# A hybrid decoder block on eight cores: four down tiles in unsplit fp32, attention sums on four strips, cross-attention probabilities turned between memory units

**Profile.** How to read it: one execution, slowest core, us unless ns; L and a number is a source line. 1 busy time by engine, 2 the same in 40 slices (tenths; PEclk the granted TensorE clock), 3 DMA queues, 4 the chain that set the end, 5 groups by cost and what they waited for, 6 DMA issues and landing times.

```text
span 499.6 us, 8330 instructions; the slowest of 8 cores (495.4 to 499.6 us)
## 1 busy us (share of the span) xinstructions
PE 481.6 (96%) x3442; PEld 430.5 (86%) x3442; DVE 283.3 (57%) x532; ACT 161.2 (32%) x298; POOL 121.3 (24%) x90
## 2 busy tenths in 40 slices
PE   4999999999999999999998999998999999989996
PEld 2666788889899999989886899968999999989885
DVE  2693899973453104589665444462245555587673
ACT  3841534322043124470311333332132111112662
POOL 0035043300503322335865111610200000090000
PEclk9999999999999999999998999998888888887887
DMA  7697011107931111511433159830899888886931
GB/s 200 210 311 224 1 40 46 42 1 220 261 109 43 43 43 43 169 45 44 127 91 121 43 153 284 252 114 20 259 334 350 299 245 245 244 248 191 306 126 42
DMA packets 22165, 77.32 MB, mean 155 GB/s; under 512 B 2606, under 2 KB 3248, under 8 KB 22128
## 3 DMA queue, kind: packets, MB, share of 16 engines
q1 hardware_dynamic: 21952, 76.79, 49.9%
q10 hardware_dynamic: 144, 0.00, 0.0%
q0 software_dynamic: 32, 0.00, 0.0%
HBM read 76.26 MB, written 0.52 MB: 154 GB/s over the span
## 4 chain that ended last, share of the span: by engine, by line
PE 88%; DVE 6%; DMA 3%; ACT 1%; issue 1%; SPq 0%; DVEq 0%; ACTq 0%
PE psum L1175 17%; PE psum L1775 15%; PE psum L1776 15%; PE psum L1777 15%; PE psum L1086 8%; PE psum L1858 4%; DMA ring<-wall 2%; PE psum L620 1%; PE psum L1161 1%; DVE key_max L979 1%; DMA ring<-xT 1%; PE psum L1143 1%; PE psum L594 1%; PE psum L1100 1%; PE psum L406 1%
## 5 line engine op out<-in xcount | busy, mean ns | idle before, releaser
L1462 POOL TENSOR_SCALAR w_hi<-ring 128x1024 fp32r<-128x1024 f32 x28 | 30.5, 1090 | 196.0 <-PE psum L1777 120.0
L1464 POOL TENSOR_TENSOR w_lo<-ring,w_hi 128x1024 fp32r<-128x1024 f32 x28 | 69.7, 2490 | 2.3
L1775 PE MATMUL psum<-x_hi,w_hi 128*128 128x512 f32 x128 | 53.2, 416 | 7.2 <-DVE w_lo L1606 6.7
L1175 PE MATMUL psum<-gained,more_ring 128*128 128x128 f32 (+1 forms) x384 | 53.7, 313 | 1.6 <-DVEq L1346 1.6
L1175 PEld LDWEIGHTS psum<-gained,more_ring 128*128 128x128 f32 x384 | 53.0, 227 | 1.8 <-DVEq L1346 1.8
L1775 PE MATMUL psum<-w_hi,x_hi 128*128 128x256 f32 x192 | 54.2, 282 | 0.0
L1776 PE MATMUL psum<-w_lo,x_hi 128*128 128x256 f32 x192 | 53.6, 279 | 0.0
L1777 PE MATMUL psum<-w_hi,x_lo 128*128 128x256 f32 x192 | 53.6, 279 | 0.0
L1777 PE MATMUL psum<-x_hi,w_lo 128*128 128x512 f32 x128 | 51.5, 403 | 0.0
L1776 PE MATMUL psum<-x_lo,w_hi 128*128 128x512 f32 x128 | 51.5, 403 | 0.0
L1175 PE MATMUL psum<-gained,ring 128*128 128x130 f32 (+1 forms) x320 | 43.4, 308 | 0.0
(11 more groups left out here) (356 smaller groups left out, 957.9 us busy)
## 6 DMA issues: line engine op xcount, KB each, us to landing
ring<-wall SPq DMA_DIRECT2D x96, 512.0 KB, 5.2
more_ring<-wall SPq DMA_DIRECT2D x36, 512.0 KB, 6.6
ring<-xT SPq DMA_DIRECT2D x7, 512.0 KB, 6.1
ring<-wall SPq DMA_DIRECT2D x2, 384.0 KB, 9.6
const<-consts SPq DMA_DIRECT2D x1, 646.5 KB, 9.2
x_own<-xown SPq DMA_DIRECT2D x1, 532.0 KB, 8.6
ring<-xT SPq DMA_DIRECT2D x2, 256.0 KB, 4.5
out<-out_sb SPq DMA_DIRECT2D x2, 256.0 KB, 2.3
```

The lines of the kernel that those rows point to most:

```text
L1175: mm = pe.matmul(tail_bank(i)[:, 0:NO - c0], weights(R_UP + i)[:, k, :], HX[:, k, c0:NO], start=k == 0, stop=k == KT - 1)
L1462: pool.tensor_scalar(hi, slot(ring), 1.0, 1.0, ALU.mult, ALU.mult).then_inc(E("w_rounded"), 1)
L1464: pool.tensor_tensor(lo, slot(ring), hi.bitcast(F32), ALU.subtract).then_inc(E("w_split"), 1)
L1775: pe.matmul(out, hi_w, hi_x, start=first, stop=False, **form)
```

**Old kernel.**

| | us |
|---|---|
| time before, median of 3 runs | 501.85 (501.48 to 502.39) |
| the profiled execution's own time | 501.38 |
| its span, slowest core (core 2) | 499.6; the other cores 495.4 to 499.4 |
| TensorE busy (matmuls) | 481.6, 96% |
| VectorE, ScalarE, GpSimd busy | 283.3, 161.2, 121.3 |
| share of the chain that ended last: TensorE, VectorE, DMA, ScalarE | 88%, 6%, 3%, 1% |

**Reference program.**

```python
h = rms_norm(x, ln_mix)                      # x: 1024 tokens x 1024
(fq, fk, fv, ff, ...) = split_columns(h @ w_in)
y_fox = forgetting_attention(fq, fk, fv, ff) # 4 heads of 64, softmax over all earlier keys, then rms_norm
y_ssd, y_gla, y_hgrn = ...                   # three chunked recurrences, 256 wide each
x = x + concat(y_fox, y_ssd, y_gla, y_hgrn) @ w_out

q = rms_norm(rms_norm(x) @ w_q)              # 4 heads of 256
k, v = split(rms_norm(mem) @ w_kv)           # 256 memory tokens
x = x + (softmax(q @ k.T / 16) @ v) @ w_o

gate, val = split(rms_norm(x) @ w_up)        # 2 x 2816
gate = causal_depthwise_conv(gate)           # width 3
x = x + (silu(gate) * val) @ w_down          # 2816 x 1024
```

**Modification.** Three parts. First, down tiles 0 to 3 (`DOWN_PLAIN`) are no longer split: TensorE multiplies the plain fp32 activations (`act_plain`) with the plain tile out of the ring, `down_early` on GpSimd is gone, a plain tile's slot is freed by its matmuls, and ScalarE rounds tile 4 ahead of the last up tiles. Second, the attention product: `weighted(p)` keeps only the products with the values, now in bank 7, and `weighted(0)` stands ahead of the third mixer's norm; the sums of the probabilities of all four heads are one new function, `sums()`, on strips of 32 columns; the norm after them is fed from the sums by extra matmuls on TensorE in place of an addition on VectorE. Third, the cross-attention: the probabilities are transposed in two parts, one after u14 and one in the middle of u15, the second part is copied out by VectorE in place of ScalarE, the product waits for each half of the memory values on its own, and GpSimd holds back the split of u14 until the queries are normed.

```diff
-        "fox_rows": 1, "fox_v": 1, "fox_ms": 1, "q_norm": 1, "probs": 2, "probs2": 0}
+        "fox_rows": 1, "fox_v": 1, "fox_ms": 1, "q_norm": 1, "probs": 1, "probs2": 1}
...
+DOWN_PLAIN = 4
...
+        ABP = nc.alloc_sbuf_tensor_at("act_plain", [P, DOWN_PLAIN, OWN], F32, offset=X_AT)
...
...
             for u in range(2, N_KV):
                 if u == N_KV - KV_LATE:
                     x_squares_added(pool, 0)
+                if u == N_KV - 2:
+                    pool.wait_ge(E("q2_norm"), XA_HEADS)
                 split(W_KV + u, ring_of_kv(u), u % 2)
             x_squares_added(pool, 1)
-            down_early(pool)
         def pe_mixers(pe, split_matmuls):
             n_kv = [0]
 
...
                             pe.wait_ge(E("kv_out"), KT + v)
                             pe.wait_ge(E("rm_t"), 1)
                         for k in range(2 * q, 2 * q + 2):
+                            if between and k == 2 * q + 1:
+                                between()
                             c = slice(512 * (k % 2), 512 * (k % 2) + 512)
                             for m in range(2):
                                 w = slice(P * m, P * m + P)
...
             def weighted(p):
                 pe.wait_ge(E("expd"), 2 * p + 2)
                 if p == 0:
-                    pe.wait_ge(E("y_read"), 3)
                     pe.wait_ge(E("biased"), 6)
-                for bank, of in ((3, lambda t, h: VT[:, 0, t, 64 * h:64 * h + 64]), (6, lambda t, h: ONES[:, 0:64])):
-                    for t in range(KT):
-                        for hh in range(2):
-                            h = 2 * p + hh
-                            mm = pe.matmul(PS[bank][64 * hh:64 * hh + 64, NO * p:NO * p + NO], of(t, h), PT[:, h, t, :],
-                                           start=t == 0, stop=t == KT - 1, skip_group_check=True)
-                if p == 1:
-                    mm.then_inc(E("y_mm"), 1)
+                for t in range(KT):
+                    for hh in range(2):
+                        h = 2 * p + hh
+                        pe.matmul(PS[7][64 * hh:64 * hh + 64, NO * p:NO * p + NO], VT[:, 0, t, 64 * h:64 * h + 64], PT[:, h, t, :],
+                                  start=t == 0, stop=t == KT - 1, skip_group_check=True)
+
+            def sums():
+
+                for t in range(KT):
+                    for h in range(4):
+                        mm = pe.matmul(PS[6][32 * h:32 * h + 32, 0:NO], ONES[:, 0:32], PT[:, h, t, :], start=t == 0, stop=t == KT - 1,
+                                       skip_group_check=True)
+                mm.then_inc(E("y_mm"), 1)
 
             def h_att(k):
 
...
 
             def y_ms(j):
 
-                pe.wait_ge(*((E("y_sq"), j + 1) if j < 3 else (E("y_pre"), 2)))
+                pe.wait_ge(E("y_sq"), j + 1)
+                if j == 3:
+
+                    pe.matmul(both(2), B64, flat(TMP[:, 0:2, :]), start=True, stop=False, skip_group_check=True)
+                    for p in range(2):
+                        for hh in range(2):
+                            h = 2 * p + hh
+                            mm = pe.matmul(PS[2][64 * hh:64 * hh + 64, NO * p:NO * p + NO], HM4[:, h:h + 1].to_broadcast([P, 64]), TMP[:, 2, :],
+                                           start=False, stop=p == 1, skip_group_check=True)
+                    mm.then_inc(E("y_ms"), 1)
+                    return
                 pe.matmul(PS[2][:, 0:2 * NO], ONES[:] if j == 2 else B64, flat(TMP[:, 2:4, :] if j == 2 else TMP[:, 0:2, :]), start=True, stop=True)\
                   .then_inc(E("y_ms"), 1)
 
...
             pe.wait_ge(E("y_read"), 2)
             s_out()
             kv("s_ms")
+            weighted(0)
             y_ms(2)
             max_turned(1)
             kv("fox_rows")
             max_rows(1)
-            weighted(0)
             kv("fox_v")
             weighted(1)
+            sums()
             kv("fox_ms")
             y_ms(3)
             pe_tail(pe, split_matmuls, kv)
...
                     if j:
                         act.wait_ge(E("y_done"), j)
                     if j == 3:
-                        act.activation(flat(TMP[:, 2:4, :]), both(6), ACT.Square, scale=EPS ** 0.5)
-                    act.activation(flat(TMP[:, 0:2, :]), both(3), ACT.Square).then_inc(E("y_sq"), 1)
+                        act.activation(TMP[:, 2, :], PS[6][:, 0:NO], ACT.Square, scale=(EPS / 32) ** 0.5)
+                    act.activation(flat(TMP[:, 0:2, :]), both(7 if j == 3 else 3), ACT.Square).then_inc(E("y_sq"), 1)
 
             def rstd(j):
                 act.wait_ge(E("y_ms"), j + 1)
...
                         ins = dve.scalar_tensor_tensor(ow(o[g]), TMP[:, g, :], par(P_SN, g), TMP[:, 2 + g, :], ALU.mult, ALU.mult)
                         link(ins) if g == 0 else ins.then_inc(E("y_done"), 1)
                     return
-                if j == 3:
-                    dve.wait_ge(E("y_sq"), 4)
-                    dve.tensor_tensor(TMP[:, 0:2, :], TMP[:, 0:2, :], TMP[:, 2:4, :], ALU.add).then_inc(E("y_pre"), 1)
                 dve.wait_ge(E("y_rs"), j + 1)
                 y = flat(TMP[:, 0:2, :])
-                dve.tensor_tensor(y, both(3), flat(TMP[:, 2:4, :]), ALU.mult).then_inc(E("y_read"), 1)
+                dve.tensor_tensor(y, both(7 if j == 3 else 3), flat(TMP[:, 2:4, :]), ALU.mult).then_inc(E("y_read"), 1)
                 dve.wait_ge(E("y_read"), j + 1)
                 first = OWNED.index(o[0])
                 dst = flat(OW[:, first:first + 2, :])
...
 
         def down_split(f):
 
-            return w_split(W_DOWN + f) if f < DOWN_SLOTS else (E("down_lo"), f - DOWN_SLOTS + 1)
+            return (E("down_mm"), f + 1) if f < DOWN_PLAIN else (E("down_lo"), f - DOWN_PLAIN + 1)
 
         tail_bank = lambda n: PS[(4, 5, 2, 3)[n % 4]]
 
...
                     for kk in range(2):
                         mm = pe.matmul(PSUM[0:HQ, at:at + N_MEM], QT[:, 2 * h + kk, HQ * qt:HQ * qt + HQ], KM[:, 2 * h + kk, :], start=kk == 0, stop=kk == 1)
                 mm.then_inc(E("scored"), 1)
-            kv("probs")
-            for qt in range(2):
-                if qt:
-                    kv("probs2")
+            def probs_turned(qt):
+
                 pe.wait_ge(E("normed"), 4 + qt + 1)
                 for m in range(2):
                     for h in range(XA_HEADS):
                         at = N_MEM * h + P * m
                         mm = pe.transpose(PS[6 - 4 * qt + m][:, HQ * h:HQ * h + HQ], SX[0:HQ, qt, at:at + P], IDN[0:HQ, 0:HQ])
                 mm.then_inc(E("p_tr"), 1)
+
+            kv("probs")
+            probs_turned(0)
+            kv("probs2", lambda: probs_turned(1))
             pe.wait_ge(E("pt_out"), 4)
-            pe.wait_ge(E("kv_out"), KT + 2)
             for n in range(KT):
+                if n % 4 == 0:
+                    pe.wait_ge(E("kv_out"), KT + 1 + n // 4)
                 if n >= 4:
                     pe.wait_ge(E("o_out"), n - 3)
                 for m in range(2):
...
             for f in range(NF):
                 s = f % DOWN_SLOTS
                 pe.wait_ge(E("act_done"), f + 1)
+                if f < DOWN_PLAIN:
+
+                    got(pe, R_DOWN + f)
+                    for h in range(2):
+                        mm = pe.matmul(PS[h], ABP[:, f, :], slot(R_DOWN + f)[:, 512 * h:512 * h + 512], start=False, stop=False, skip_group_check=True)
+                    mm.then_inc(E("down_mm"), 1)
+                    continue
                 pe.wait_ge(*down_split(f))
                 for h in range(2):
                     c = slice(512 * h, 512 * h + 512)
...
                     act.activation(SX[0:HQ, qt, N_MEM * h:N_MEM * h + N_MEM], PSUM[0:HQ, at:at + N_MEM], ACT.Exp, bias=STAT[:, 0, j:j + 1],
                                    accum_out=STAT[:, 1, j:j + 1]).then_inc(E("expd"), 1)
             kv("probs")
-            for qt in range(2):
-                if qt:
-                    kv("probs2")
-                act.wait_ge(E("p_tr"), 2 + qt + 1)
-                for m in range(2):
-                    act.activation(PTX[:, m, :, HQ * qt:HQ * qt + HQ], quad(PS[6 - 4 * qt + m][:, 0:4 * HQ]), ACT.Copy).then_inc(E("pt_out"), 1)
+            act.wait_ge(E("p_tr"), 3)
+            for m in range(2):
+                act.activation(PTX[:, m, :, 0:HQ], quad(PS[6 + m][:, 0:4 * HQ]), ACT.Copy).then_inc(E("pt_out"), 1)
+            kv("probs2")
             x_squares(1)
             x_rstd(1)
             act.preload_act_table_set(EXP_TANH)
...
 
                 got(act, R_DOWN + f)
 
-                act.wait_ge(E("down_mm"), f - DOWN_SLOTS + 1)
+                if f >= DOWN_PLAIN + DOWN_SLOTS:
+                    act.wait_ge(E("down_mm"), f - DOWN_SLOTS + 1)
                 act.activation(DWH[:, f % DOWN_SLOTS, :], slot(R_DOWN + f), ACT.Copy).then_inc(E("down_hi"), 1)
 
             for f in range(NF):
...
                                bias=par(P_FB, f)).then_inc(E("fy"), 1)
                 act.wait_ge(E("fc"), f + 1)
```

(22 more changed lines are left out.)

**Forecast.** TensorE was taken to set the end (96% busy, 88% of the chain); attention -4.3, cross-attention -4.1, up tiles -3.0 and down tiles +2.1 gave -9.3 us, so 492.5 us, range 489.0 to 497.0.

**Outcome.** The kernel now needs 6.2% less time.

| | us |
|---|---|
| before, median (4 runs on this chip) | 501.67 (501.45 to 502.39) |
| changed, median (4 runs) | 470.56 (470.28 to 470.86) |
| changed over before | 0.9378, 95% interval 0.9361 to 0.9394 |
| predicted | 492.5, range 489.0 to 497.0 |

31.1 us less, where 9.3 had been forecast. The direction was right, the size was not. Ratios with an interval leave out executions in which one half of the chip ran slower at a lower clock; here that slowing is the very effect in question, so for the decisive kernels the executions are given one by one.

A forecast was written before the change was run, and what follows sets the result against it.

The forecast's parts named there:

- a clock that sets in earlier: Whole kernel: a steady clock of 0.81 setting in earlier would take back a few us; no chance of its own given.
- The attention: Attention: value products of heads 0 and 1 moved into the third norm's wait, sums on four strips; sum -4.3 us.
- a new wait of 0.8: Attention: later exponentials have less TensorE work ahead of them, about 0.8 us of new wait.
- The forecast's clock term: Attention, after the third norm's wait: some 1.8 us of low clock spared; nine 0.23 us steps took 0.43.
- The cross-attention: Cross-attention: product starts about 2.5 us earlier, its 32 recorded matmuls take 3.6 us instead of 5.2; sum -4.1 us.
- the wait of about 1 us at the scores: Cross-attention: 1 us at the scores counted in the gain from transposes inside units, quicker query norms and VectorE's copies.
- Plain down tiles: Down tiles: plain 512-column matmul costs 1.05 us against 0.79 split, four clocks a column; eight of them +2.1 us.
- GpSimd's preparation gone: Up tiles: TensorE's 1.58 us wait and 1.4 us lost at clock 0.60 instead of 0.81 both go; -3.0 us.
- the two items on down tiles: Up and down tiles: -3.0 us from GpSimd no longer preparing down tiles, +2.1 us for eight plain matmuls.

**Why the prediction missed: the clock of 0.81 did not come back.**

The forecast was 492.5 us, 9.3 less than before; the kernel takes 470.6, 31.1 less.

**The main cause.** In the kernel before, TensorE's granted clock is 0.81 from about 350 us to the end (on all eight cores of the profiled execution, on one to four pairs of cores in others), and the cores that have it set the time; in the changed kernel it is 1.00 there on every core. On one chip, where each kernel was run several times, the kernel before took 500.7 to 502.3 us in six executions, each with cores at 0.81, and 482.99 us in the one where no core had it; the changed kernel took 469.97 to 470.90. So of 30.8 us there (501.16 less 470.41), 18.2 are the 0.81 and 12.6 are waits and matmul time; the 482.99 is a single execution, so the division rests on one value. The changed kernel had no core at 0.81 in eight executions, in two jobs. The part of the change that keeps it away is the cross-attention: with only the transposes of the probabilities and their copies put back, on the same chip, five of six executions had the 0.81 again and took 492.7 to 495.6 us.

**The step that failed.** The prediction took the 0.81 behind 350 us, in the projection w_o and the up and down tiles, as given, priced everything there at it, and so put the gain from its going at nothing. It named only a clock that sets in earlier as a risk, not one that stays away. Nothing in the trace of one kernel could say that the same dense stages run at 1.00, but the row at hand gave a hint: the slice where the clock first falls follows the transposes, a wait and, on seven of eight cores, a stretch of half clock, while fp32 matmuls just as dense had run at 1.00 from 288 to 323 us:

```profile
288.00:323.00 35.00, 35.00 (x292) 34.10 (x291) 17.66 (x44) 12.20 (x30) 9.87 (x11) 1.00 0.78 230
352.00:450.00 98.00, 96.42 (x724) 96.21 (x723) 51.77 (x159) 18.48 (x45) 15.12 (x14) 0.81 0.89 281
```

A level whose start is not explained by the work that runs under it should have been a branch of the forecast with a price, and the trace of the kernel before held the price. A record of a plain fp32 matmul of 128 columns took 0.112 us at 1.00 (10.75 us for 96) and 0.133 at 0.81 (72.55 for 544), a split step 0.23 and 0.26: over the 145 us behind 350 about 21 us, as an estimate. The clock ratio alone, 0.19 of 145, gives 27 and is too much. Beside each other in one execution, cores with 0.81 ended 19 to 22 us behind cores without it. In the kernel before only 18.2 came of it; that its own waits grow at the full clock, as the one beside GpSimd does (below), would explain the difference, but no trace of it without 0.81 was kept.

**What sets the 0.81 off, as far as the runs show it.** Putting only the transposes and their copies back behind the last memory unit, u15, brought it back in five of six executions, on one or two pairs of cores, at 492.7 to 495.6 us (in the one that was profiled from 343 us on, nine to ten us after the wait); in the sixth the kernel took 473.7. That the wait alone does it is refuted: with only a wait of 1.54 us added at the same place the kernel took 471.9 us and no core left 1.00, in a job where the kernel before had cores at 0.81 in all seven executions. Neither did a wait of 2.0 us near 268 us (473.6 us) nor one of up to 5.5 near 430 (475.9 us). Half clock is not the trigger either: in the profile of the kernel with the transposes put back, the struck cores had none before the 0.81, and the two cores that had it stayed at 1.00 later. What differs is the thin stretch in front of the wait, sixteen transposes of 65 columns, or the copies' move to ScalarE, but the two were not separated, and the kernel with the transposes put back and the one with the wait alone ran on different chips. What sets the 0.81 off therefore stays open. And in another job the 0.81 came in every kernel from 118 us on, whatever the waits; there the kernel before took 505.6 and variants of the changed kernel 498.4 to 501.4. The changed kernel itself was not run there. So the 31 us hold for the two jobs in which the changed kernel ran, and are not sure elsewhere.

The Trainium skill, "TensorE: Matmul & The Clock Gate", section "Seeing it yourself", describes a peak-current limiter that takes a whole die (four of the eight cores) to 13/16 of the clock within about 5 to 20 us of a third core starting dense matmuls and holds it while the load lasts. The level (0.81) and the persistence agree with the kernel before; the rest does not hold here: in the changed kernel TensorE was busy for 455.7 of 468.5 us with a mean clock of 0.998 to 1.000 on all eight cores, and in the kernel with the transposes put back one pair of a die fell while the other pair of that die kept 1.00. In the job where 0.81 came from 118 us on, it also let go while TensorE stayed busy (1.00 from 140 to 290 us, busy 148.51 of 150). The measurement decides.

**The attention**, forecast at -4.3 us: sums on four strips, value products laid into the wait for the third norm, a new wait of 0.8, and 1.8 for half clock. Right in its steps, about 1 us too large in size: with the attention alone put back the kernel took 473.6 us, 3.1 to 3.2 more than the changed kernel's 470.4 to 470.6 in other jobs. In the two profiled executions the output projection begins at 288.54 us with the attention put back and at 284.79 in the changed kernel, 3.75 apart, where 4.3 had been forecast: the value products of two heads take 2.00 us, not 1.86, and the extra norm matmuls 0.59, not 0.45. The forecast's clock term counted nine steps at 0.43 us; the trace has seven, and the stretch of 4 us at 0.57 cost 1.7, not 1.8. In the other three executions with the attention put back three or four cores had a mean clock of 0.998 or more, against one in the profiled one, and the kernel took 0.4 to 0.8 us less, so the medians lie closer still. The sums take 1.92 us where 3.7 was read before, the new wait is 0.7, and the wait of 2.05 us is gone.

**The cross-attention**, forecast at -4.1 us: right in mechanism. With transposes and copies put back the one execution without 0.81 took 473.7, 3.3 us more; the wait of about 1 us at the scores stayed gone in that run, as in the trace after, and what removed it (the held-back split on GpSimd was the reason forecast) was not run alone. The product with the memory values takes 3.6 us in the chain in place of 5.2, as forecast.

**Plain down tiles**, forecast to cost 2.1 us: the rate of four clocks a column was right. A 512-column matmul takes 0.86 us (6.87 us for eight matmuls in sixteen records), a split one three times 0.23. At the full clock eight of them cost 8 x (0.86 - 0.70) = 1.3 us; 2.1 was the price at 0.81, and there it was right: a core at 0.81 took 8.40 us for the eight, 1.05 each.

**GpSimd's preparation gone**, forecast at -3.0 us (a wait of 1.58 and 1.4 for the lower clock after it): mis-sized, for the same reason. With all down tiles split again and GpSimd preparing the first four, at the full clock, the kernel took 475.9 us, 5.3 to 5.5 more than the changed one in other jobs. VectorE is held up for the same 14 us, but a TensorE at 1.00 overtakes it sooner: it waited 3.2 to 5.5 us on seven of eight cores, against 1.5 to 2.3 at 0.81. The slowest core waited 5.39 us and then worked some 4.4 us at half clock, 2.2 lost; 5.4 + 2.2 - 1.3 is 6.3, and that core ended at 473.9, 6 us behind the cores of the changed kernel. So the two items on down tiles together were worth -5.4 and not -0.9.

The parts add up: 3.2 + 3.3 + 5.4 and about 1 for the wait at the scores are 12.9 us, against 12.6 measured without the 0.81. Two of the four come from another job, one from a single execution and the last from the trace alone, so the closeness is partly luck.

**What to carry to other kernels.**

A granted clock that falls at one point and stays low is not a property of the stages behind it: look at what ran just before the fall, ask whether equally dense work ran at 1.00 elsewhere in the same trace, and give the forecast a branch for either level, since every price behind that point depends on it. Preparation on GpSimd that slows VectorE costs TensorE more, the faster TensorE runs; trading it for some more matmul time on four of 22 tiles (0.86 in place of 0.70 us a matmul) paid 5.4 us here. Short transposes and copies laid between long matmuls cost no wait here (3.3 us against gathering them at the stage's end). Measure in more than one job and on more than one chip before calling a clock effect a gain.

**What the runs showed of the hardware.**

- The 0.81 comes on pairs of cores, not on dies: one pair at 0.943 mean clock and 490.9 us beside six cores at 0.996 to 1.000 and 468.9 to 471.7 us in one execution.
- The same kernel may or may not fall to it: the kernel before 482.99 once and 500.7 to 502.3 six times on one chip.
- Eight cores of dense fp32 and fp32r matmuls ran at a mean clock of 0.998 to 1.000 over 468.5 us, TensorE busy for 455.7 of them.
- At 0.81 a record of a plain fp32 matmul of 128 columns took 0.133 us against 0.112 at 1.00, a split step of 512 columns 0.26 against 0.23: less than the ratio of the clocks (1.23).
- Readiness for it differs between jobs: in one it came from 118 us on in every variant that was traced, in two others not before 340 us. The job with the early 0.81 and a later one, in which of the kernels run only the one before had it, are recorded under the same chip number.
- Four 32-column strips work beside each other: 64 records of 128x130 took 1.92 us, against 3.7 for 64 on two strips.
- VectorE's operations of 128x128 took 1.0 to 2.3 us beside GpSimd's of 1.0 to 2.4 us, against 0.23 to 0.35 alone.
